# Prompt attention: where the convolution's matmul unit stands in TensorE's order, in 13 of 64 slots

**Profile.** One profiled execution on the slowest core, in us unless ns is written; L12 is line 12 of the kernel. 1 busy time (PEld: TensorE's weight loads), 2 busy tenths in 40 slices (PEclk: granted clock), 3 DMA queues, 4 the chain that ended last, 5 costly groups with the idle time before them and its releaser, 6 DMA issues. The chain is left out here.

```text
span 2719.1 us, 46480 instructions
## 1 busy us (share of the span) xinstructions
PE 2580.6 (95%) x16293; PEld 1688.9 (62%) x16293; DVE 1991.1 (73%) x3029; ACT 1552.2 (57%) x2634; POOL 856.6 (32%) x1053
## 2 busy tenths in 40 slices
PE   8999999999999989999999988999999699999988
PEld 6866888977999944655456655455555444444433
DVE  4986963666998269888877746675453689999968
ACT  2133888763677656888888857521010166666646
POOL 3532433322433301224443324111330133333346
PEclk9999999999999999999999999999999699999999
DMA  4312433221444432200210138744652498988877
GB/s 125 117 54 66 135 113 111 65 76 40 131 137 135 141 108 78 83 23 20 75 51 28 37 117 301 256 140 149 233 173 74 167 364 338 345 320 328 324 248 286
DMA packets 241758, 415.58 MB, mean 153 GB/s; under 512 B 31284, under 2 KB 156988, under 8 KB 232586
## 3 DMA queue, kind: packets, MB, share of 16 engines
q1 hardware_dynamic: 176978, 252.38, 28.0%
q0 software_dynamic: 26160, 85.89, 9.3%
q10 hardware_dynamic: 38416, 74.56, 7.4%
HBM read 319.93 MB, written 96.91 MB: 153 GB/s over the span
## 5 line engine op out<-in xcount | busy, mean ns | idle before, releaser
L565 PE MATMUL p_ps_acc<-p_x_hi,p_w_hi 128*128 128x352 f32 (+3 forms) x1480 | 524.1, 354 | 1.8 <-DVE p_x_lo L871 1.7
L565 PE MATMUL p_ps_acc<-p_x_hi,p_w_lo 128*128 128x352 f32 (+3 forms) x1480 | 515.1, 348 | 0.0
L565 PE MATMUL p_ps_acc<-p_x_lo,p_w_hi 128*128 128x352 f32 (+3 forms) x1480 | 515.1, 348 | 0.0
L914 DVE SCALAR_TENSOR_TENSOR g_shared<-g_late,p_taps,g_shared 128x1024 f32<-128x1024 f32 x360 | 436.2, 1239 | 8.5
L565 PEld LDWEIGHTS p_ps_acc<-p_x_hi,p_w_hi 128*128 128x128 f32 (+1 forms) x1480 | 276.4, 187 | 49.3 <-issue 21.7
L3605 PE MATMUL e_ps_G<-l_wgu,e_xT 128*32 x656 | 292.3, 599 | 1.0 <-ACT e_xT L3666 1.0
L565 PEld LDWEIGHTS p_ps_acc<-p_x_lo,p_w_hi 128*128 128x128 f32 (+1 forms) x1480 | 276.8, 187 | 25.3 <-issue 0.5
L565 PEld LDWEIGHTS p_ps_acc<-p_x_hi,p_w_lo 128*128 128x128 f32 (+1 forms) x1480 | 276.1, 187 | 25.7
L3605 PE MATMUL e_ps_G<-g_shared,e_xT 128*32 128x512 f32 x656 | 291.9, 598 | 0.0
L3605 PE MATMUL e_ps_G<-g_late,e_xT 128*32 128x512 f32 x1312 | 291.9, 598 | 0.0
L487 POOL CAST p_w_hi<-g_late 128x1024 fp32r<-128x1024 f32 x74 | 97.8, 1322 | 592.3 <-PE p_ps_acc L565 572.3
(11 more groups left out here) (645 smaller groups left out, 5586.5 us busy)
## 6 DMA issues: line engine op xcount, KB each, us to landing
g_late<-in_w_in_dram SPq DMA_DIRECT2D x72, 512.0 KB, 4.0
l_wgu<-in_w_gate_dram SPq DMA_DIRECT2D x32, 1024.0 KB, 8.8
l_wgu<-in_w_up_dram SPq DMA_DIRECT2D x32, 1024.0 KB, 11.2
l_wd<-in_w_down_dram SPq DMA_DIRECT2D x30, 1024.0 KB, 12.4
yb<-e_y ACTq DMA_DIRECT2D x41, 512.0 KB
featT<-p_stage ACTq DMA_DIRECT2D x28, 528.0 KB
g_late<-featT SPq DMA_DIRECT2D x54, 256.0 KB, 5.6
featT<-p_stage ACTq DMA_DIRECT2D x24, 512.0 KB
```

Of the source, the lines that this page charges most:

```text
L565: m = nc.tensor.matmul(bank(n, tb)[0:rows, first:width], wp[:, slot, k, 0:rows], xp[:, k, at], start=(k == 0 and i == 0), stop=(k == KD - ...
L914: ch.mark(nc.vector.scalar_tensor_tensor(dst, src, wt, dst, ALU.mult, ALU.add))
```

**Starting point.**

| | before |
|---|---|
| median of 3 runs | 2725.16 us (2724.14 to 2728.49) |
| the profiled execution | 2720.78 us, span 2719.1 us |
| TensorE (PE) busy over the span | 2580.6 us, 95% |
| VectorE (DVE) / ScalarE (ACT) busy over the span | 73% / 57% |
| 965 to 1030 us: PE, DVE, ACT busy | 61.91, 56.97, 38.82 of 65 us |
| 1290 to 1330 us: PE, DVE, ACT busy | 39.56, 33.57, 35.01 of 40 us |
| 32 units B | 974.3 to 1463.7 us, eight matmuls of 592 ns that overlap |
| PE's waits from 965 to 1470 us for loads of wc_blk | 5.3 us, 3 times |

**Reference program.**

```python
def dsa_prompt(q, k, v, qi, ki, wi):
    ...
        idx = indexer_select(sl(qi), sl(wi), ki, qpos, k_sel)   # relu(q_idx . k_idx) weighted over 8 heads, top 256
        valid = idx <= qpos[None, :, None]
        return sparse_attend(sl(q), gather_rows(k, idx), gather_rows(v, idx), valid)
...
def conv_branch(u_hist, conv_w, conv_b, ln_g, ln_b, w_conv_out):
    ...
    y = jax.nn.silu(layer_norm(y, ln_g, ln_b))
    return jnp.einsum('bsc,cd->bsd', y, w_conv_out)
```

**Modification.** In 13 rows of TENSOR_ORDER the unit B moves. In slots 2 to 6 and 32 to 37 it moves from the end of the slot to the place behind the transposes and in front of D0; in slot 27 it moves in front of V, in slot 43 in front of S1. Nothing else is changed: the other engines' orders, the buffers and the order of the transposes' banks stay as they are.

```diff
 TENSOR_ORDER = [row.split() for row in """
 S0 T0 T1 D0 D1 B V
 T0 T1 S0 V D0 D1 B
-S0 T0 T1 D0 V D1 B
-S0 T0 T1 D0 V D1 B
-S0 T0 T1 U D0 V D1 B
-T0 T1 S0 O D0 V D1 B
-S0 T0 T1 D0 V D1 B
+S0 T0 T1 B D0 V D1
+S0 T0 T1 B D0 V D1
+S0 T0 T1 U B D0 V D1
+T0 T1 S0 O B D0 V D1
+S0 T0 T1 B D0 V D1
 T0 S0 T1 V D0 D1 B
...
-S0 T0 S1 T1 D0 D1 V B
+S0 T0 S1 T1 D0 D1 B V
...
 S0 T0 T1 D0 B D1 V
-S0 T0 U T1 D0 V D1 B
-T0 T1 S0 O D0 V D1 B
-S0 T0 T1 D0 V D1 B
-S0 T0 T1 D0 V D1 B
-T0 S0 T1 U D0 V D1 B
-S0 T0 T1 O D0 V D1 B
+S0 T0 U T1 B D0 V D1
+T0 T1 S0 O B D0 V D1
+S0 T0 T1 B D0 V D1
+S0 T0 T1 B D0 V D1
+T0 S0 T1 U B D0 V D1
+S0 T0 T1 O B D0 V D1
 T0 T1 S0 B D0 D1 V
...
-S0 T0 T1 S1 V B
+S0 T0 T1 B S1 V
```

**Estimate beforehand.** The prediction took TensorE to bound the kernel where the change acts; 38 us for nine B distances, 8 for slot entries, 4 for a load, less 2, made about 48 to 50 us more: 2775 us, range 2752 to 2800.

**After the run.** New time over old: 1.0125, so slower.

| | before | after |
|---|---|---|
| median | 2724.65 us (4 runs, 2718.72 to 2728.49) | 2757.93 us (4 runs, 2749.86 to 2763.98) |
| ratio, 95% interval | | 1.0125 (1.0105 to 1.0144) |
| the profiled execution's span | 2719.1 us | 2755.3 us |
| TensorE (PE) busy over the span | 2580.6 us | 2591.1 us |

The account below looks back on a forecast made before the run.

Parts of the forecast that it names:

- TensorE bounds the kernel there, and nothing behind takes up a delay: Slots 2 to 6: TensorE works almost without a gap, units B 8.67 us apart; nothing behind has slack for the 48 to 50 us.
- B waits for its weights, because ScalarE issues the load behind D1's relus and both exponentials: Single buffer wc_blk: its load is issued when T1 can start and lands 3.1 us later, so B must wait it out.
- the prediction's rival: Weights landed by T1's end, B fills waits before D0 and S1: about 2721 us; chances 0.03 faster, 0.04 within 0.2%.
- The chain of relus and exponentials itself: ScalarE after D1: last relu ends 1.15 us later, exponentials about 1.0 after that, before the load's issue.
- Nine distances from B to B of 12.8 us instead of 8.67, so 38 us: Slots 3 to 6 and 33 to 37: each distance between successive units B grows by 4.2 us, 38 us in all.
- Entering slots 2 and 32, and the slots 7 and 38 that begin without B in front: about 2 us each: Entering slots 2 and 32 costs about 2 us each; so do 7 and 38, where no B covers relu and exponential.
- 4 us more for the 1 MB load in slot 37, and 2 us back where D0 waited for VectorE: Slot 37: B waits an estimated 4 us more for a 1 MB load; B filling D0's waits for VectorE returns about 2.
- Slots 27 and 43 hardly change: The moves of B in slots 27 and 43 should hardly change the time; no size given.

**Why the direction and the time were right, and which step was wrong.**

The kernel became slower by 33 us, and the main cause is that B, the convolution's unit of eight matmuls (3.7 us), no longer stands behind D1, the last index products of a slot. It used to cover ScalarE's chain from D1 to the next slot's scores S0 and transposes T0: emptying the two score banks (relus), counts of the key search, two exponentials. With D1 last in eleven slots TensorE waits for this chain, 15.7 us for exponentials and 5.9 us for relus, where it had waited for neither. Two comparisons show it. With B and V both put behind D1, and B still not at the slot's end, the kernel took 2729.2 us, 0.3% above before instead of 1.25%. And 0.8 us of idle ScalarE work put into that chain in each of the eleven slots cost nothing in the kernel before (ratio 0.9989, interval 0.9976 to 1.0002) and 12 us in the changed one.

Point by point, what the prediction (2775 us, range 2752 to 2800, slower at 0.93) said:

- *TensorE bounds the kernel there, and nothing behind takes up a delay.* Right: the lag of 40 us at slot 45 is 36 us at the end of the trace, and the difference lies within how executions differ.
- *B waits for its weights, because ScalarE issues the load behind D1's relus and both exponentials.* This step failed. The load is issued 0.15 us after D1 ends (997.18 against 997.03), before the last relu, the exponentials and the copy that stand ahead of it in ScalarE's program have run (the copy starts at 998.83). So the 3.1 us of the load run beside the chain, not after it. In eight of the eleven moved slots B waited for no weights at all, in the others (2, 3 and 37) 2.44, 1.17 and 2.07 us. This was also the condition of the prediction's rival, that the weights have landed by the end of T1; the kernel became slower all the same. The wait for weights rose from 5.3 to 8.1 us, and a kernel with two weight buffers, which waits for no weights, took 2757.1 us, as much as the changed kernel (2757.9). Only the traces suggest a gain of some 6 us.
- *The chain of relus and exponentials itself.* It was in the sum, as 2.1 us of each distance from B to B, but as a road to the load, and left out as what S0 and T0 wait for, other than in slots 7 and 38. It is the main term.
- *Nine distances from B to B of 12.8 us instead of 8.67, so 38 us.* The distances after were 10.9 to 14.2 us, 12.3 on average, near the forecast, but made of other parts: no 3.1 us for a load behind the chain, instead 1.57 us for a count in the late slots and slower matmuls. And 8.67 us was one short slot taken for all: the nine distances before were 8.7 to 11.4 us, 9.5 on average. The nine grew by 24.8 us, not 38. The wrong base alone, nine times 0.84 us, is 7.5 of the 17 us by which the time was forecast too high.
- *The clock.* It was not in the sum at all. The same matmuls were busy 13.7 us longer up to slot 45, with the granted clock at 0.95 and 0.87 in the changed stretches. The B of slot 37 took 6.63 us, where it had taken 3.67.
- *Entering slots 2 and 32, and the slots 7 and 38 that begin without B in front: about 2 us each.* Less the D0, V and D1 that moved past B, slot 2 cost 2.3 us, slot 32 nothing, slots 7 and 38 some 3.6 and 6.1 us; 1.7 and 2.9 us of these last two are the slower B in front of them.
- *4 us more for the 1 MB load in slot 37, and 2 us back where D0 waited for VectorE.* Both were too large: B of slot 37 waited 2.07 us instead of 1.61, both by the trace for the weights issued behind that load, and D0 and D1 waited 0.6 us for VectorE instead of 1.4.
- *Slots 27 and 43 hardly change.* Right for 27. Slot 43, where B moved in front of the second scores S1, cost 2.7 us over slots 43 and 44; that the scores' later arrival delays the exponentials is how I read it, and was not tried alone.

So the direction came from a loss of cover that the prediction had seen mainly as a later load, and the time landed in its range partly by luck: two missing terms (clock and counts) stood in for one that was not there.

**What to carry to other kernels.**

In an in-order engine's program, ask of each unit not only what it waits for but what it hides: a matmul block that depends on little belongs behind the unit whose results another engine must clear before the next one can start. To test whether a unit covers another engine's chain, lengthen that chain a little under both orders; the cost appears only where nothing covers it. When one slot's period is used for a sum over many slots, take the mean over those slots, and add the cost of a lower TensorE clock wherever the change makes TensorE wait.

**What the runs showed of the hardware.**

A DMA that ScalarE issues did not wait for the instructions ahead of it to have run. In slot 2 of the changed kernel the load of B's weights left 1.65 us before the copy that precedes it in the program (997.18 and 998.83), right after the last semaphore that anything ahead of it waited for, the end of D1. The Trainium skill, page "Perfetto Trace Analysis", section "DVE / Act Engine Instruction", describes how ScalarE takes its compute instructions: each is pushed into a wait queue, after which the sequencer is ready for the next one, and goes on to an execution FIFO when its semaphores are satisfied. The trace agrees in that the load went out 1.65 us before the copy ran.

TensorE's clock fell after waits each of which was short, 2.84 us at most for ScalarE. In the changed kernel T0 of slot 33 waited 2.72 us, after some 20 us with no wait that long. The granted clock was 1.00 (2.4 GHz) from 1317 to 1324 us, 0.50 (1.2 GHz) from 1327 to 1331 and 1.00 again from 1333.5 to 1336. TensorE, slots 32 to 33 of the changed kernel:

```profile
1323.89 0.49 PE L1515 MATMUL q_ps_s<-a_keys,g_late 64*128 64x128 f32 x4
1327.10 1.54 PE L1547 MATMUL q_ps_t<-g_ident,q_sm 128*128 128x128 f32 x6 [2.72 <-ACT q_sm L1659]
...
1331.06 4.67 PE L1589 MATMUL q_ps_t<-g_late,q_wc_blk 128*128 128x512 f32 x8
1335.66 1.99 PE L1515 MATMUL q_ps_s<-a_keys,g_late 64*128 64x512 f32 x8
```

B took 4.67 us there, and D0 behind it 1.99 us again, its time at a granted clock of 1.00. The waits of 2.44 us in slot 2 and of 1.30 and 1.17 us in slot 3 left B at 3.67 us, while in slot 5, where T0 had waited 1.72 us, B took 4.87 us. So the length of the one wait in front of B does not tell whether it runs slower.
